# Layer 1 attention: two extra weight slots, another order of the projections, an output projection by head groups

**Profile.** How to read it: one execution, slowest core, us unless ns; L and a number is a source line. 1 busy time by engine, 2 the same in 40 slices (tenths; PEclk the granted TensorE clock), 3 DMA queues, 4 the chain that set the end, 5 groups by cost and what they waited for, 6 DMA issues and landing times.

```text
span 620.4 us, 8882 instructions; the slowest of 8 cores (615.0 to 620.4 us)
## 1 busy us (share of the span) xinstructions
PE 575.9 (93%) x3608; PEld 487.8 (79%) x3608; DVE 383.5 (62%) x576; ACT 317.8 (51%) x394; POOL 181.1 (29%) x95
## 2 busy tenths in 40 slices
PE   0989989999999899999999999999998598999996
PEld 0879889878886578888998989989776366877875
DVE  6567644726966654577534333343568967988884
ACT  4584564331535555354534444344254675868762
POOL 2402894222442000006655646546212000000000
PEclk9989989999999999999999999999999689999999
DMA  8956542521051304669864563554553324999970
GB/s 245 290 191 248 215 145 86 187 90 46 3 201 69 137 2 144 231 190 326 323 221 188 163 237 143 202 206 144 196 170 135 122 90 196 314 327 347 343 294 35
DMA packets 17032, 115.45 MB, mean 186 GB/s; under 512 B 2016, under 2 KB 2272, under 8 KB 3552
## 3 DMA queue, kind: packets, MB, share of 16 engines
q1 hardware_dynamic: 15552, 108.98, 50.4%
q10 hardware_dynamic: 1440, 5.90, 2.8%
HBM read 114.35 MB, written 0.52 MB: 185 GB/s over the span
## 4 chain that ended last, share of the span: by engine, by line
PE 71%; DVE 13%; ACT 6%; issue 4%; DMA 4%; POOL 2%; SPq 0%; ACTq 0%; DVEq 0%
PE ps L418 22%; PE ps L420 21%; PE ps L419 21%; DVE W_lo L1314 7%; ACT W_hi L949 3%; DMA raw<-w_in 2%; PE ps L666 2%; DMA raw<-xs_in 1%; PE ps L651 1%; PE ps L639 1%; POOL W_lo L1826 1%; POOL st L1833 1%; PE ps L726 1%; PE ps L477 1%; DVE Z L1725 1%
## 5 line engine op out<-in xcount | busy, mean ns | idle before, releaser
L1314 DVE TENSOR_TENSOR W_lo<-raw,W_hi 128x2048 fp32r<-128x2048 f32 (+1 forms) x95 | 186.0, 1980 | 90.0 <-ACT W_hi L949 89.8
L949 ACT ACTIVATE W_hi<-raw 128x2048 fp32r<-128x2048 f32 x95 | 179.0, 1909 | 67.8 <-PE ps L420 34.0
L1826 POOL TENSOR_TENSOR W_lo<-raw,W_hi 128x768 fp32r<-128x768 f32 x45 | 134.8, 3003 | 191.9 <-ACT W_hi L949 191.9
L418 PE MATMUL ps<-W_hi,hT_hi 128*128 128x512 f32 (+1 forms) x256 | 96.0, 375 | 16.7 <-DVE hT_lo L1322 14.2
L419 PE MATMUL ps<-W_lo,hT_hi 128*128 128x512 f32 (+1 forms) x256 | 93.1, 364 | 0.0
L420 PE MATMUL ps<-W_hi,hT_lo 128*128 128x512 f32 (+1 forms) x256 | 92.9, 363 | 0.0
L418 PE MATMUL ps<-W_hi,a_hi 128*128 128x512 f32 x192 | 76.1, 396 | 3.8 <-DVE a_lo L1793 3.6
L419 PE MATMUL ps<-W_lo,a_hi 128*128 128x512 f32 x192 | 75.0, 391 | 0.0
L420 PE MATMUL ps<-W_hi,a_lo 128*128 128x512 f32 x192 | 74.9, 390 | 0.0
L418 PE MATMUL ps<-H_hi,W_hi 128*128 128x256 f32 x256 | 72.5, 283 | 0.0
L420 PE MATMUL ps<-H_hi,W_lo 128*128 128x256 f32 x256 | 72.5, 283 | 0.0
(11 more groups left out here) (211 smaller groups left out, 870.2 us busy)
## 6 DMA issues: line engine op xcount, KB each, us to landing
raw<-w_in SPq DMA_DIRECT2D x92, 1024.0 KB, 6.2
raw<-xs_in SPq DMA_DIRECT2D x7, 1024.0 KB, 8.9
raw<-xt_in SPq DMA_DIRECT2D x3, 1024.0 KB, 8.9
nlm<-nlm_in ACTq DMA_DIRECT2D x2, 1024.0 KB, 5.9
gB<-gains_in ACTq DMA_DIRECT2D x3, 512.0 KB, 4.1
raw<-xt_in SPq DMA_DIRECT2D x2, 512.0 KB, 9.1
X<-xs_in ACTq DMA_DIRECT2D x1, 1024.0 KB, 7.9
bias<-bias_in ACTq DMA_DIRECT2D x1, 768.0 KB, 7.2
```

Of the source, the lines that this page charges most:

```text
L418: mm(o, a[0], b[0], start=first, stop=False)
L949: A(W_hi[:, W_AT[w], :], src, ACT.Copy).then_inc(w_hi, 1)
L1314: E.tensor_tensor(W_lo[:, s, c], raws[RAW_AT[RI[name]]][:, c], W_hi[:, s, c].bitcast(f32), ALU.subtract).then_inc(w_lo_dve, 1)
L1826: E.tensor_tensor(W_lo[:, s, c], raws[RAW_AT[RI[name]]][:, c], W_hi[:, s, c].bitcast(f32), ALU.subtract).then_inc(w_lo_pool, 1)
```

**Old kernel.**

- median time, 3 runs: 621.79 us (620.45 to 621.82)
- the profiled execution's own time: 622.28 us
- its span, slowest core (others 615.0 to 618.2): 620.4 us
- TensorE busy: 575.9 us, 93%
- VectorE busy: 383.5 us, 62%
- ScalarE busy: 317.8 us, 51%
- GpSimd busy: 181.1 us, 29%
- DMA moved: 115.45 MB, mean 186 GB/s

**Task.**

```python
def swa_mixer(h, positions, w_qkv, b_qkv, w_out, q_gain, k_gain, sinks):
    ...
    proj = h @ w_qkv + b_qkv
    q, k, v = jnp.split(proj, cuts, axis=-1)
    q = rope(rmsnorm(to_heads(q, SWA_Q_HEADS), q_gain), positions, ROPE_DIMS, ROPE_THETA)
    k = rope(rmsnorm(to_heads(k, SWA_KV_HEADS), k_gain), positions, ROPE_DIMS, ROPE_THETA)
    ...
    o, _ = banded_attn(q, k, v, SWA_WINDOW - 1, sinks.reshape(SWA_KV_HEADS, g))
    return from_heads(o).astype(h.dtype) @ w_out

def sq_relu_mlp(h, w_up, w_down):
    return jnp.square(jax.nn.relu(h @ w_up)) @ w_down
```

**Patch.** Chunks Q0 and Q1 get two slots of their own, in memory that is free late in the layer 0 MLP, and are split there (after steps 9 and 10 of 16) instead of after it. The projections run Q0, KV7, KV6, Q1. The split of OB0 is placed ahead of the bias of Q1; those of OB1, OB2 and OB3 stand between the head groups. The output projection of head group g (chunk OBg, 12 matmuls, `project_out1`) runs between the attention of the groups. The splits of UB0a and UB0b still stand ahead of the residual addition on VectorE, and on ScalarE UB1a's joins them ahead of the norm. Some buffers move.

```diff
-           + ["KV0", "KV1", "Q0", "Q1", "Q2", "Q3"]
+           + [... (["Q0"] if j == EARLY + 2 else ["Q1"] if j == EARLY + 3 else [])]
+           + ["KV0", "KV1", "Q2", "Q3"]
...
TensorE
-            project1(("KV", 7), ("KV0", "KV1"), 1, True, after_half)
-            project1(("Q", 0), ("Q0", "Q1"), 1, True)
-            pe.wait_ge(nT_lo, 8)
-            project1(("KV", 6), ("KV0", "KV1"), 0, False)
...
-            turn_keys1(1, 1)
-            project1(("Q", 1), ("Q2", "Q3"), 1, True, lambda d: d == KD - 2 and turn_queries1(0))
+            project1(("Q", 0), ("Q0", "Q1"), 1, True, after_half)
+            project1(("KV", 7), ("KV0", "KV1"), 1, True)
+            pe.wait_ge(nT_lo, 8)
+            project1(("KV", 6), ("KV0", "KV1"), 0, False, lambda d: d == 4 and turn_queries1(0))
+            project1(("Q", 1), ("Q2", "Q3"), 1, True, lambda d: d == 2 and turn_keys1(1, 1))
...
+            def project_out1(g):
+                pe.wait_ge(m1_ready, g + 1)
+                chunk("OB%d" % g)
+                for c in range(2):
+                    for k in (2 * g, 2 * g + 1):
+                        if (g, c, k) == (KVH - 1, 1, KD - 1):
+                            norm_turn(4, 1, 4, 0)
+                        w = 1024 * (k % 2) + 512 * c
+                        last = three(ps[:, 2 + c, :], (m1_hi[:, k, :], m1_lo[:, k, :]), pair("OB%d" % g, w, w + 512),
+                                     k == 0, k == KD - 1)
...
-            for g in range(1, KVH):
-                turn_probs1(g)
-                values1(g - 1)
-            values1(KVH - 1)
...
+            values1(0)
+            turn_probs1(1)
+            pe.wait_ge(z_max, 3)
+            project_out1(0)
+            values1(1)
+            turn_probs1(2)
+            project_out1(1)
+            values1(2)
+            turn_probs1(3)
+            project_out1(2)
+            values1(3)
+            project_out1(3)
...
ScalarE
-            for g in range(KVH):
-                probs_T1(g)
-                if g + 2 < KVH:
-                    probs1(g + 2)
-                if g >= 1:
-                    out1(g - 1)
-                if g >= 2:
-                    split("OB%d" % g)
-            out1(KVH - 1)
-            for c in range(2):
+            probs_T1(0)
+            out1(0)
+            probs1(2)
+            probs_T1(1)
+            split("OB1")
+            probs1(3)
+            out1(1)
+            split("OB2")
+            probs_T1(2)
+            out1(2)
+            split("OB3")
+            probs_T1(3)
+            out1(3)
+            for c in range(3):
                 split(after("OB%d" % c))
...
VectorE
-            queries1(1, lambda: maxima1(0))
-            maxima1(1)
+            maxima1(0)
+            queries1(1, lambda: maxima1(1))
             normalise1(0)
-            split("OB0")
-            split("OB1")
             maxima1(2)
             normalise1(1)
+            out1_lo(0)
             maxima1(3)
+            split("OB1")
             normalise1(2)
-            out1_lo(0)
+            out1_lo(1)
+            split("OB2")
             normalise1(3)
-            for g in (1, 2):
-                out1_lo(g)
-                split("OB%d" % (g + 1))
-            out1_lo(KVH - 1)
-            for c in range(2):
-                split(after("OB%d" % c))
+            out1_lo(2)
+            split("OB3")
+            out1_lo(3)
+            split(after("OB0"))
+            split(after("OB1"))
```

More of the change, by code:

```diff
@@ L40 @@
 N0, N1 = 16, 8
+EARLY = 9
 W_NAMES = (["RK", "DV0", "DV1", "RG0", "RG1", "RQ", "XF0", "XF1", "XF2", "RV0", "RV1", "DK0", "DK1", "DQ0", "DQ1", "EV0", "EV1"]
            + ["OA%d" % c for c in range(4)]
-           + [n for j in range(N0 + 1) for n in (["UA%d" % j] if j < N0 else []) + (["DA%d" % (j - 1)] if j else [])]
-           + ["KV0", "KV1", "Q0", "Q1", "Q2", "Q3"]
+           + [n for j in range(N0 + 1) for n in (["UA%d" % j] if j < N0 else []) + (["DA%d" % (j - 1)] if j else [])
+              + (["Q0"] if j == EARLY + 2 else ["Q1"] if j == EARLY + 3 else [])]
+           + ["KV0", "KV1", "Q2", "Q3"]
            + ["OB%d" % c for c in range(4)]
@@ L51, with slot_of @@
 WI = {n: i for i, n in enumerate(W_NAMES)}
-W_AT = [(w - 2 * (w >= WI["EV0"]) - 2 * (w >= WI["Q2"])) % W_SLOTS for w in range(len(W_NAMES))]
+def slot_of(w):
+    n = W_NAMES[w]
+    if n in ("Q0", "Q1"):
+        return W_SLOTS + int(n[1])
+    return (w - 2 * (w >= WI["EV0"]) - (w > WI["Q0"]) - (w > WI["Q1"])) % W_SLOTS
+W_AT = [slot_of(w) for w in range(len(W_NAMES))]
 W_BEFORE = [max([q for q in range(w) if W_AT[q] == W_AT[w]], default=None) for w in range(len(W_NAMES))]
@@ L73 @@
          + list(DK_ORDER) + [("DV", t) for t in range(4, T)]
-         + [("KV", 7), ("Q", 0), ("KV", 6), ("Q", 1)])
+         + [("Q", 0), ("KV", 7), ("KV", 6), ("Q", 1)])
 GI = {g: i for i, g in enumerate(GEMMS)}
@@ L89 @@
 P_BUFS = 4
-ALONE = ["EV0", "EV1", "OA0", "OA1", "OA2", "OA3", "UA0", "UA1", "DA0", "UA2"] + W_NAMES[WI["Q0"]:]
+ALONE = ["EV0", "EV1", "OA0", "OA1", "OA2", "OA3", "UA0", "UA1", "DA0", "UA2"] + W_NAMES[WI["Q2"]:]
 POOL_TURN = [sum(n not in ALONE for n in W_NAMES[:w + 1]) for w in range(len(W_NAMES))]
@@ L184, in cols @@
             return st[:, col[0] - n:col[0]]
+        W_hi_of = [W_hi[:, s, :] for s in range(W_SLOTS)] + [place("W_hi4", g_at, [P, CHUNK], f32r)[:, :],
+                                                            place("W_hi5", lo_at + 6144, [P, CHUNK], f32r)[:, :]]
+        W_lo_of = [W_lo[:, s, :] for s in range(W_SLOTS)] + [place("W_lo4", pt_at, [P, CHUNK], f32r)[:, :],
+                                                            place("W_lo5", lo_at + 14336, [P, CHUNK], f32r)[:, :]]
         raw23 = place("raw23", v_at, [P, 2, CHUNK])
@@ L254, in build_program @@
         bias = place("bias", lo_at, [P, 3, 512])
[L255 to L258, removed]
+        Gkv = place("Gkv", hi_at + 20480, [P, OWN, 512])
+        Gq = place("Gq", lo_at + 6144, [P, D])
+        k1n = place("k1n", hi_at + 4096, [P, OWN, KVH, 2, HD])
+        q1n = place("q1n", lo_at + 10240, [P, QH, HD])
         swm = place("swm", lo_at + 22528, [P, 2 * P])
@@ L261, in build_program @@
         qT1 = place("qT1", hi_at + 16384, [P, QH // 2, P])
-        m1_hi = place("m1_hi", hi_at + 20480, [P, KD, P], f32r)
-        m1_lo = place("m1_lo", hi_at + 4096, [P, KD, P], f32r)
+        m1_hi = place("m1_hi", lo_at + 14336, [P, KD, P], f32r)
+        m1_lo = place("m1_lo", lo_at + 18432, [P, KD, P], f32r)
+        junk1 = [place("junk1_%d" % i, hi_at + 12288 + 4096 * i, [P, D]) for i in range(OWN)]
+        sqk = place("sqk", hi_at + 8192, [P, OWN, 256])
+        sqq = [place("sqq0", hi_at + 10240, [P, 512]), place("sqq1", pt_at, [P, 512])]
         PT_1 = place("PT_1", pt_at, [P, 2, D])
@@ L291, in gemm_bank, with score_bank1 @@
         def gemm_bank(n):
+            if n >= GI[("Q", 0)]:
+                return ps[:, (2, 3, 0, 1)[n - GI[("Q", 0)]], :]
             return ps[:, 6 + n % 2 if beside_scores(n) else n % GB, :]
+        def score_bank1(g):
+            return 2 * ((g + 1) % 2)
         raw_full = [sem("raw_full%d" % i) for i in range(6)]
@@ L337, in build_program @@
         CHUNK_USED["RG0"], CHUNK_USED["XF0"] = (rg0_used, 1), (xf0_used, 1)
-        ADDED = ["OA0", "OA1"] + ["DA%d" % j for j in range(N0 - 2)] + ["OB0", "OB1"] + \
+        ADDED = ["OA0", "OA1"] + ["DA%d" % j for j in range(N0 - 2)] + ["OB0", "OB1", "OB2"] + \
                 ["DB%d%s" % (j, h) for j in range(N1 - 1) for h in "ab"]
@@ L343, in build_program @@
         ACC_OA, ACC_DA, ACC_OB, ACC_DB = 4, 8, 10, 12
-        for names, banks_done in ((("OA2", "OA3"), ACC_OA), (("DA%d" % (N0 - 2), "DA%d" % (N0 - 1)), ACC_DA), (("OB2", "OB3"), ACC_OB)):
+        for names, banks_done in ((("OA2", "OA3"), ACC_OA), (("DA%d" % (N0 - 2), "DA%d" % (N0 - 1)), ACC_DA), (("OB3",), ACC_OB)):
             for n in names:
@@ L357, in bank_read @@
             if name in ("KV", "Q"):
-                return b_added, n - GI[("KV", 7)] + 1
+                return b_added, n - GI[("Q", 0)] + 1
             return g_act, sum(g[0] != "Y" for g in GEMMS[:n + 1])
@@ L369, in after @@
         def after(name):
-            w = WI[name] + W_SLOTS
-            return W_NAMES[w] if w < len(W_NAMES) else None
+            return next((n for w, n in enumerate(W_NAMES) if w > WI[name] and W_AT[w] == W_AT[WI[name]]), None)
         block = ctx.enter_context(nc.Block())
@@ L428, in pair @@
                 s = at_chunk(name)
-                return W_hi[:, s, a:b], W_lo[:, s, a:b]
+                return W_hi_of[s][:, a:b], W_lo_of[s][:, a:b]
             def free_bank(n):
@@ L824, in turn_keys1 @@
                 last.then_inc(t1_done, 1)
-            turn_keys1(1, 1)
-            project1(("Q", 1), ("Q2", "Q3"), 1, True, lambda d: d == KD - 2 and turn_queries1(0))
+            project1(("Q", 0), ("Q0", "Q1"), 1, True, after_half)
[3 more added lines that the diff above has]
```

(101 more changed lines are left out.)

**Forecast.** Where the change acts, latency between VectorE, ScalarE and TensorE was taken as the bound. 621.8 us plus 1.2 for the later residual addition minus 0.4 for UB1a's earlier split gave 622.6 us, range 617.5 to 626.

**Effect.** Run time went up by 0.81%.

The changed kernel takes 626.42 us, the kernel before 621.79 us (medians); the ratio is 1.0081, 95% interval 1.0062 to 1.0101. The change costs 0.8%, little but clear of the noise. The spans of the cores, 615.0 to 620.4 us before, are 618.4 to 623.3 us. Ratios compare only executions in which no die stands out by a lower clock and a longer time; beside the last two kernels of the table most cores of the kernel before were granted 0.95 instead of 0.98, and the last one has a single such execution, so both are judged by the stage and the rest.

A forecast was written before the change was run, and what follows sets the result against it.

The forecast's parts named there:

- The projections: "I expect nothing": Projections ahead of layer 1 attention: no gain, VectorE's string keeps its length, Q1's bias again done near 478 us.
- Two splits leave the chain, the second copy of probabilities 2.6 us earlier: Attention: two splits holding up the third group, 4.40 us, leave the chain; second transposed-probabilities copy about 2.6 us earlier.
- The gaps on ScalarE: Attention: engines hand groups round with 12 output matmuls (2.8 us) between; 4 us of gaps, last output copy near 510.5 us.
- TensorE gets its clock back sooner and the gaps close: Attention, opposite case: output matmuls fill TensorE, last copy near 506.5, addition near 512.5, kernel 618.3 us; chance of faster 0.34.
- The output projection itself ends about 3 us earlier: Layer 1 output projection: ends about 3 us earlier, though the residual addition starts 1.2 us later, near 517.0 us.
- The splits ahead of the residual, 1.9 and twice 2.2 us: Before the residual addition: splitting UB0a and UB0b takes 1.9 us for ScalarE's part and twice 2.2 us on VectorE.
- UB1a's early split gives back 0.4 us: Behind the residual: UB1a, split earlier, gives back about 0.4 us.
- The MLP passes a shift through; layer 0 takes the extra splits: Layer 1 MLP: only 0.7 us of transfer waits, so shifts reach the end; layer 0 MLP's extra splits fit idle time.

The follow-up runs named there:

- the last two kernels of the table: Kernel with output projection last but TensorE's order of the change (stage 82.4 us); changed kernel with OB1's, UB0a's, UB0b's and UB1a's splits moved later (stage 71.4 us).
- the last one: Changed kernel with OB1's low split behind the third group's normalising and the UB splits behind residual or norm: stage 71.4 us, rest 107.0 us.

**Why the prediction was wrong.**

The forecast was 622.6 us (617.5 to 626), no change within 0.3%. Measured were 626.42 us, just above the range, and 0.81% more than before. The mechanism of the loss was foreseen, but priced too low.

**The main cause.** The output projection by head groups costs more than its overlap is worth. TensorE runs its program in order, so the 12 output matmuls of one group stand ahead of the transposes and the value product of the next, and ScalarE and VectorE, which need these, wait; their splits of output weights stand in the same string. With the output matmuls put back behind the last group, together with the output copies and the splits of OB1 to OB3 and UB1a, and with the new slots, the new order of the projections and OB0's early split kept, the stage from the end of the layer 0 MLP to the residual fell from 78.0 to 69.5 us (74.4 before the change) and the kernel took 0.9895 of the time before (0.9859 to 0.993). With only TensorE's order of the change put into that kernel the stage was 82.4 us: there, on core 1, the third group's probabilities were ready at 493.5 us and transposed from 497.5 us on, right behind 12 output matmuls and a value product. The places of the splits are the other part: in the changed kernel with OB1's low split moved behind the third group's normalising the stage was 75.5 us, and 71.4 with the splits of UB0a and UB0b moved behind the residual as well. The stage and the rest behind it, up to the end of the core's span, were together 183.3 us in the changed kernel, 178.4 with both of these moves, and 174.2 with the output projection last.

**The projections: "I expect nothing".** The bias of Q1 came 34.7 us after the stage began, before 35.8 us: 1.1 us earlier. This small gain was missed. The kernel with the output projection last shows what slots, order and OB0's early split are worth together: 4.9 us of the stage.

**Two splits leave the chain, the second copy of probabilities 2.6 us earlier.** Right: it came 3.2 us earlier (52.6 instead of 55.8 us after the beginning of the stage).

**The gaps on ScalarE: this step failed, by its size.** The forecast put 4 us of gaps on ScalarE behind the second copy of probabilities, with 2.8 us for each round of 12 output matmuls, so its last output copy was to come 3.7 us later than before (near 510.5 us). The gaps were 8.45 us on core 1 (1.80, 4.75 and 1.90) and 6.9 us or more on every core, and the copy came 6.7 us later there, 6.0 in the median. The longest gap is TensorE's second round: behind a wait of 4.1 us for the third group it ran eight transposes in 1.97 us, then 12 output matmuls in 4.74 us, ten of them at 0.43 us each, and only then the product with the values that ScalarE waited for. The granted clock from 498.17 to 504.87 us was 0.55. The rounds ahead of and behind this one ran at 0.23 us a matmul, but for the first of the third round (0.42 us). The forecast had read a granted clock of 0.52 and 0.66 in this stretch and still took every round at the full rate. The wait of 4.1 us, for which it names no term, comes from both halves of OB1's split ahead of the third group's normalising.

**TensorE gets its clock back sooner and the gaps close.** This was the other side of the forecast. The clock was higher than before from 490 to 500 us (0.87 instead of 0.66), as TensorE had its first 12 output matmuls there, but lower from 500 to 510 us (0.79 instead of 1.00), behind the wait of 4.1 us, and the gaps did not close. Holding the clock up with 18 discarded matmuls ahead of the first round took 1.9 us from the stage; the second round still ran at 0.43 us there, so what the clock costs in all stays open.

*TensorE: Matmul & The Clock Gate* of the Trainium skill, Part 1, says that the clock gate that follows the engine's activity passes half of the pulses or all of them, and that it falls back when the engine idles. The trace agrees: ahead of the wait of 4.1 us output matmuls took 0.23 us, behind it ten took 0.43 us and the next two 0.23 and 0.24 us.

**The output projection itself ends about 3 us earlier.** Wrong: the last output matmul ahead of the residual's normalising ended 74.6 us after the beginning of the stage, before 74.9 us (medians), 0.3 us earlier.

**The splits ahead of the residual, 1.9 and twice 2.2 us.** Right: the residual followed the last copy by 6.6 us. Moving them behind it shortened the stage by 3.5 us, of which the start of the MLP gave back 1.7.

**UB1a's early split gives back 0.4 us.** No such gain is seen: the rest grew by 0.5 us instead. TensorE waited 4.9 us for the normalised residual, before 1.0 us, and the MLP's first matmuls ran at 0.43 us. No run moves UB1a's split alone, so its own share stays open.

**The MLP passes a shift through; layer 0 takes the extra splits.** Right: ScalarE waited 0.7 us for a transfer, as before, and layer 0 stayed at 437 us.

In sum the stage was to lose 1.2 us and lost 3.6, by the gaps on ScalarE; the rest was to gain 0.4 and lost 0.5.

**What to carry to other kernels.**

Before filling an engine's idle time with useful work, ask who is waiting for what stands behind it: here the idle engine was a link in a chain that goes round between engines, and the filling was added to the rounds. What paid here was to take off the chain what other engines can do earlier (4.9 us of the stage with OB0's early split, the new slots and the new order together), and to leave the 48 output matmuls in one piece at the end, at the full clock. A round of matmuls behind a wait is to be priced at the clock that the trace shows for that stretch.

*Perfetto Trace Analysis* of the Trainium skill, Matmul Optimizations, asks for matmuls back to back in batches, since the engine scales its power with its utilisation. The runs agree: the kernel with 48 output matmuls in one batch was granted 1.00 from 500 to 510 us and took 0.9895 of the time before; with four batches of 12 it was 0.79 and 1.0081. The places of the splits differ between these two as well.

**What the runs showed of the hardware.**

Matmuls whose result nobody reads made the stage shorter: with 18 of them in a wait of 5.3 us, the granted clock of the 12 us around was 1.00 instead of 0.73 and the stage 1.9 us shorter.

Transposes of float32 tiles run at either level: eight took 1.97 us within the 10 us that were granted 0.58, and 1.10 us within the next 10 us, granted 0.91 (TensorE's timeline of the kernel with the output projection last, core 1):

```profile
488.58 1.97 PE L870 MATMUL ps<-const,Z 128*128 128x128 f32 x8
...
492.19 1.10 PE L870 MATMUL ps<-const,Z 128*128 128x128 f32 x8
```

*TensorE: Matmul & The Clock Gate* of the Trainium skill, Part 4, says that the full clock does not engage for transposes. This trace differs, and the measurement decides: once the clock had risen, the second eight took little more than half the time of the first.
